# Reordered routing with paired bf16 one-hots and idle matmuls, and the last expert in parts with norms around its second tile

### What is the reference?

```python
x = layer_norm(ALPHA * x + mixer(x), ln1_g, ln1_b)
# experts: the best of 4 groups, then the best 2 of its 4 experts
g_idx = argmax(x @ w_rg + b_rg)
top_v, top_i = top_k(e_logits_of_group, 2)
top_w = softmax(top_v) * g_prob[g_idx]
gate = sum(one_hot(g_idx * 4 + top_i, 16) * top_w)
for e in range(16):
    y = y + gate[:, e:e+1] * ((silu(x @ w_gate[e]) * (x @ w_up[e])) @ w_down[e])
x = layer_norm(ALPHA * x + y, ln2_g, ln2_b)
```

### What was edited?

- **Routing.** Constants, keys and one-hots become bf16, with each per-row value stored twice, so that broadcast operands are read as adjacent pairs; `FAR` becomes 128, so that the key of the first tile stays small. The clearing of `Mb` and one cast move into the loop of the first norm; the spreading of the gates moves behind the first tile's one-hot and index; `lo_unit(0, 1)` moves ahead of the table's copy; TensorE reads the first expert's loop bounds ahead of the table's matmuls.
- **Idle matmuls.** `keep_warm` puts 7 matmuls at the start, and 22, 8 and 24 around the routing, whose results nobody reads.
- **The end.** Expert 15 is no longer part of the loop: its first tile, second tile and further tiles have procedures of their own on each engine. `sum_rows` is loaded back after the other experts' tiles have been added; norms 0 to 2 start after the first tile's work, and the others are placed between and behind the second tile's steps. The rows of both tiles of expert 15 are gathered (`own_rows`), added to, normed and stored by scattered stores after all row tiles. `last_alone` and `last_further` cover one tile and more than two.

The core of the diff:

```diff
-        ig = mx(P)
-        it = mx(NTAB)
+        bn = [wpool[:, 180 + 18 * q:192 + 18 * q].rearrange("p (h s) -> p h s", h=2) for q in range(3)]
+        mv = [wpool[:, 192 + 18 * q:194 + 18 * q] for q in range(3)]
+        sd = [wpool[:, 194 + 18 * q:195 + 18 * q] for q in range(3)]
+        rstd = [wpool[:, 195 + 18 * q:196 + 18 * q] for q in range(3)]
+        nmr = [wpool[:, 196 + 18 * q:197 + 18 * q] for q in range(3)]
+
+
+        def pairs_of(n):
+            return mx(n).bitcast(BF16).rearrange("p (i w) -> p i w", w=2)
+
+        ig, igf = (mx(P // 2).bitcast(BF16) for _ in range(2))
+        it = mx(NTAB // 2).bitcast(BF16)
         tokid = mx(NT + 1)
+        tokid2 = pairs_of(2 * NT)
+        tcol2, rlf2, slf2 = (pairs_of(2 * NT) for _ in range(3))
+        key2 = pairs_of(NT)
...
-        EARLY = 5
-        NORMS = list(range(EARLY)) + [NT, NT - 1] + list(range(EARLY, NT - 1))
-        LAST_AT = EARLY
+        NORMS = list(range(NT + 1))
 
         def norm_rows(k):
 
             return P if NORMS[k] == NT else rows_of(NORMS[k])
 
         def norm_row(k):
-            return (xg if NORMS[k] == NT else x1c[NORMS[k]])[0:norm_rows(k)]
+            return (own_rows[0] if NORMS[k] == NT else x1c[NORMS[k]])[0:norm_rows(k)]
 
         def normed(k):
-            b = 2 if k % 2 == 0 else 0
-            return PS[0:norm_rows(k), b:b + 2, :].rearrange("p b n -> p (b n)")
+            return PS[0:norm_rows(k), 2:4, :].rearrange("p b n -> p (b n)")
+
+        own_normed = PS[:, 2:4, :].rearrange("p b n -> p (b n)")
...
-        def expert_tiles(eng, tile):
-
-            eng.wait_ge(S("counts_ready"), 2)
-
-            def one(e, splits):
-                first, last = first_last(eng, e)
+        def expert_tiles(eng, tile_bounds, tile, last_first, last_second, last_alone, last_further):
+
+            if tile_bounds is None:
+                eng.wait_ge(S("counts_ready"), 2)
+
+            def one(e, splits, bounds=None):
+                first, last = bounds or first_last(eng, e)
                 with eng.If(first < last):
                     with eng.Fori(first, last) as t:
                         tile(t, e, False)
                 tile(last, e, splits)
-            with eng.Fori(0, NE - 1) as e:
+            if tile_bounds is not None:
+                one(0, True, tile_bounds)
+            with eng.Fori(0 if tile_bounds is None else 1, NE - 1) as e:
                 one(e, True)
-            one(NE - 1, None)
+
+            first, last = first_last(eng, NE - 1)
+            last_first(first)
+            with eng.If(first < last):
+                last_second(nc.s_assert_within(first + 1, 1, MAXT - 1, skip_runtime_bounds_check_because=
+                                               "first + 1 is at most the expert's last tile"))
+                with eng.If(first + 1 < last):
+                    with eng.Fori(1, last - first) as j:
+                        last_further(nc.s_assert_within(first + 1 + j, 1, MAXT - 1, skip_runtime_bounds_check_because=
+                                                        "first + 1 + j is at most the expert's last tile"), j)
+            with eng.Else():
+                last_alone(first)
...
+            def gather_own(t, h, j=None):
+                pool.tensor_copy(own_at[h].bitcast(U32), table[:, ds(t, 1)]).then_inc(S("own_index"), 1)
+                pool.wait_ge(S("own_index"), 1 if h == 0 else 2 * j + 3)
+                pool.tensor_tensor(own_at_sample[h].bitcast(I32), own_at[h].bitcast(I32), before_sample, ALU.add
+                                   ).then_inc(S("own_index"), 1)
+
+            def own_sums(h):
+                pool.indirect_dma_start(own_rows[h], None, acc_dram,
+                                        bass.IndirectOffsetOnAxis(ap=own_at[h].bitcast(U32), axis=0),
+                                        bounds_check=TOK - 1, oob_is_err=False).then_inc(S("own_rows_in"), 16)
+
+            def store_own(h):
+                for out, at, n in ((yp, own_at[h], SEQ), (ys, own_at_sample[h], NS)):
+                    pool.indirect_dma_start(out, bass.IndirectOffsetOnAxis(ap=at.bitcast(U32), axis=0), own_rows[h], None,
+                                            bounds_check=n - 1, oob_is_err=False).then_inc(S("own_stored"), 16)
+
+            def next_rows(t):
+                pool.wait_ge(S("xe_turned"), t + 2)
+                gather(t + 2)
+                pool.wait_ge(S("rows_in"), 16 * t + 48)
+                pool.wait_ge(S("gate_rows_in"), 16 * t + 48)
+                keep_gates(t + 2)
+                index(t + 3)
+
+            def last_first(t):
+                gather_own(t, 0)
                 pool.wait_ge(S("y_stored"), 16 * t + 16)
-                pool.tensor_copy(scat, table[:, ds(t, 1)]).then_inc(S("scatter_index"), 1)
-                pool.wait_ge(S("scatter_index"), t + 1)
                 pool.tensor_tensor(carrier[:, 2:3], epsc, epsc, ALU.add).then_inc(S("sums_ready"), 1)
-                pool.wait_ge(S("rows_in"), 16 * t + 32)
-                pool.wait_ge(S("gates_in"), t + 2)
+                pool.wait_ge(S("sums_ready"), 1)
+                pool.wait_ge(S("own_index"), 2)
+                wait_lo(pool, NE - 1, 4)
+                own_sums(0)
+                next_rows(t)
+                pool.wait_ge(S("ln2_rows"), 32)
...
+            def last_second(t):
+                gather_own(t, 1, 0)
+                pool.wait_ge(S("own_index"), 4)
+                own_sums(1)
+                for k in range(NT + 1):
+                    add_shift(k)
+                pool.wait_ge(S("out_ready"), NT + 1)
+                pool.wait_ge(S("early_stored"), 16 * NT)
+                store_own(0)
+                pool.wait_ge(S("own_ready"), 1)
+                store_own(1)
+                pool.wait_ge(S("own_stored"), 64)
...
+            def dev(k):
+                q, M = k % 2, norm_rows(k)
+                act.wait_ge(S("stats2"), k + 1)
+                act.activation(sd[q][0:M], mv[q][0:M, 1:2], ACT.Sqrt, bias=epso[0:M]).then_inc(S("stdev2"), 1)
+
+            def norm(k):
+                q, M = k % 2, norm_rows(k)
+                act.wait_ge(S("norm2"), 2 * (k + 1))
+                if k >= 1:
+                    act.wait_ge(S("out_scaled"), k)
+                act.activation(normed(k), norm_row(k), ACT.Identity, bias=nmr[q][0:M], scale=rstd[q][0:M]
+                               ).then_inc(S("out_normed"), 1)
...
+            def last_first(t):
+                tile(t, NE - 1, None)
+                act.activation(warm, epso, ACT.Sqrt).then_inc(S("tail_warm"), 1)
+                dev(0)
+                norm(0)
+                dev(1)
+                y_copy(t, NE - 1)
+                norm(1)
+                dev(2)
+
+            def last_second(t):
+                silu(t, 0)
+                norm(2)
+                he_hi(t, 0)
+                silu(t, 1)
+                dev(3)
+                he_hi(t, 1)
+                norm(3)
+                for k in range(4, NT + 1):
+                    dev(k)
+                    norm(k)
+                    if k == 5:
+                        y_copy(t, NE - 1, 0)
+                act.wait_ge(S("own_stats"), 1)
+                act.activation(sd[2], mv[2][:, 1:2], ACT.Sqrt, bias=epso).then_inc(S("own_dev"), 1)
+                act.wait_ge(S("own_scales"), 2)
+                act.wait_ge(S("out_scaled"), NT + 1)
+                act.activation(own_normed, own_rows[1], ACT.Identity, bias=nmr[2], scale=rstd[2]
+                               ).then_inc(S("own_normed"), 1)
...
+                if i == NT - 1:
+                    for lo in range(NS, P, 32):
+                        dve.memset(Mb[lo:lo + 32, NT - 1, :], 0.0).then_inc(S("choices"), 1)
+                    dve.wait_ge(S("route_consts"), 9)
+                    dve.tensor_copy(vc0[:, :, 0], tokid[:, 0:NT]).then_inc(S("first_values"), 1)
...
-            do(dve.tensor_tensor(Mb, flat[0], flat[1], ALU.add))
-            for lo in range(NS, P, 32):
-                dve.memset(Mb[lo:lo + 32, NT - 1, :], 0.0).then_inc(S("choices"), 1)
+            for at in ((slice(None), slice(0, NT - 1)), (slice(0, NS), slice(NT - 1, NT))):
+                dve.wait_ge(step.sem, step.n)
+                dve.tensor_tensor(Mb[at], flat[0][at], flat[1][at], ALU.add).then_inc(S("choices"), 1)
...
-            for k, out in enumerate((gate_rows, gate_part)):
+            def spread(k, out):
                 do(dve.tensor_tensor(out, flat[k], over(wgt[:, k], NE), ALU.mult))
-            dve.tensor_tensor(gate_rows, gate_rows, gate_part, ALU.add).then_inc(S("gates_spread"), 1)
 
             dve.wait_ge(S("ranked"), 1)
             rk = bank(7, NT * NE).rearrange("p (i e) -> p i e", i=NT)
-            do(dve.scalar_tensor_tensor(key0, Mb[:, :, 0], -float(FAR), rk[:, :, 0], ALU.mult, ALU.add))
-            dve.tensor_scalar(vc0[:, :, 1], key0, -1.0, pm, ALU.mult, ALU.add).then_inc(S("first_values"), 1)
-            dve.wait_ge(S("x1_ready"), NT)
```

(211 more changed lines are left out.)

177 lines of the change are left out of this document (60 added, 117 removed).

### What does the profiler show before the change?

How to read it: one execution, slowest core, us unless ns; L and a number is a source line. 1 busy time by engine, 2 the same in 40 slices (tenths; PEclk the granted TensorE clock), 3 DMA queues, 4 the chain that set the end, 5 groups by cost and what they waited for, 6 DMA issues and landing times.

```text
span 888.4 us, 12833 instructions
## 1 busy us (share of the span) xinstructions
PE 819.6 (92%) x4258; PEld 712.6 (80%) x4259; DVE 593.0 (67%) x737; ACT 442.0 (50%) x495; POOL 353.3 (40%) x315
## 2 busy tenths in 40 slices
PE   6999999999999999389999999999999999999930
PEld 6999999998788886278887878888888888888820
DVE  4099999966675564899888983139821541956287
ACT  5211232546632222538898884248923543857143
POOL 1423564472000000057765554236632442655354
PEclk9999999999999999589999999999999999999975
DMA  8211111103547321759999998239982473892466
GB/s 293 55 48 47 48 47 48 34 14 115 217 181 284 131 95 78 163 223 361 390 384 376 370 392 311 47 62 357 391 270 40 128 268 60 291 374 45 93 194 239
DMA packets 61502, 167.96 MB, mean 189 GB/s; under 512 B 8531, under 2 KB 27183, under 8 KB 57382
## 3 DMA queue, kind: packets, MB, share of 16 engines
q1 hardware_dynamic: 52406, 144.64, 44.2%
q0 software_dynamic: 9072, 23.01, 12.0%
HBM read 145.01 MB, written 28.83 MB: 196 GB/s over the span
## 4 chain that ended last, share of the span: by engine, by line
PE 83%; DVE 9%; DMA 5%; issue 2%; ACT 1%; SPq 0%; ACTq 0%; DVEq 0%
PE PS L1655 29%; PE PS L1408 20%; PE PS L1672 14%; PE PS L1587 10%; PE PS L1386 5%; DMA RAW<-in_w_up 4%; PE PS L1558 2%; DVE C L1160 2%; PE PS L1435 1%; PE PS L1475 1%; DVE BIG L344 1%; DVE RAW L1325 1%; PE PS L1539 1%; DVE BIG L403 1%; DMA F<-in_x_prompt 1%
## 5 line engine op out<-in xcount | busy, mean ns | idle before, releaser
L1655 PE MATMUL PS<-BIG,TH 128*128 128x512 f32 x1248 | 296.1, 393 | 1.7 <-issue 1.7
L1655 PEld LDWEIGHTS PS<-BIG,TH 128*128 128x128 f32 x1248 | 233.5, 189 | 49.6 <-issue 1.8
L1408 PE MATMUL PS<-BIG,WD 128*128 128x352 f32 x1080 | 177.3, 325 | 0.0
L1408 PEld LDWEIGHTS PS<-BIG,WD 128*128 128x128 f32 x1080 | 174.9, 188 | 0.9
L344 DVE TENSOR_TENSOR BIG<-RAW,BIG 128x2048 fp32r<-128x2048 f32 x64 | 145.0, 2288 | 21.9 <-ACT BIG L978 21.9
L1672 PE MATMUL PS<-WD,TH 128*128 128x512 f32 x624 | 155.7, 399 | 3.1 <-DVE TH L1362 3.1
L1672 PEld LDWEIGHTS PS<-WD,TH 128*128 128x128 f32 x624 | 113.6, 189 | 25.6 <-issue 3.2
L978 ACT ACTIVATE BIG<-RAW 128x2048 fp32r<-128x2048 f32 x64 | 119.2, 1908 | 18.4 <-PE PS L1587 7.9
L296 DVE SCALAR_TENSOR_TENSOR PS<-RAW,C,PS 128x512 f32<-128x512 f32 x174 | 115.3, 742 | 0.0
L1587 PE MATMUL PS<-BIG,WD 128*128 128x512 f32 (+1 forms) x432 | 100.6, 392 | 1.8 <-DVE BIG L403 1.8
L1587 PEld LDWEIGHTS PS<-BIG,WD 128*128 128x128 f32 (+1 forms) x432 | 76.7, 179 | 22.6 <-issue 1.3
(11 more groups left out here) (216 smaller groups left out, 878.6 us busy)
## 6 DMA issues: line engine op xcount, KB each, us to landing
RAW<-in_w_gate SPq DMA_DIRECT2D x64, 512.0 KB, 6.6
RAW<-in_w_up SPq DMA_DIRECT2D x64, 512.0 KB, 10.7
MIX<-in_w_down SPq DMA_DIRECT2D x32, 1024.0 KB, 11.0
F<-in_w_in SPq DMA_DIRECT2D x17, 512.0 KB, 4.0
F<-in_x_prompt SPq DMA_DIRECT2D x10, 512.0 KB, 4.7
x_rows<-F SPq DMA_DIRECT2D x9, 512.0 KB, 2.7
sum_rows<-F SPq DMA_DIRECT2D x9, 512.0 KB, 3.6
RAW<-in_w_out SPq DMA_DIRECT2D x4, 1024.0 KB, 6.3
```

What stands on the lines that cost most here:

```text
L1408: mm = pe.matmul(bank(3 * q + g, GRP), win[:, q, ws, c, :], xT[:, xs_, c, g * GRP:(g + 1) * GRP], start=(c == 0 and ws + xs_ == 0), stop=( ...
L1655: mm = pe.matmul(bank(h), xe[:, xs_, c, :], w, start=(c == 0 and xs_ + ws == 0), stop=(c == KD - 1 and xs_ == 1))
```

### How fast was the old version?

| | |
|---|---|
| median of 3 runs | 890.18 us (889.09 to 892.25) |
| the profiled execution, first to last instruction | 888.4 us |
| TensorE (PE) busy | 819.6 us (92%) |
| VectorE (DVE) busy | 593.0 us (67%) |
| ScalarE (ACT) busy | 442.0 us (50%) |
| GpSimd (POOL) busy | 353.3 us (40%) |
| chain that ended last, by engine | PE 83%, DVE 9%, DMA 5%, issue 2%, ACT 1% |

### Did it help?

The kernel needs nearly the same time, 0.45% more.

The changed kernel takes 894.65 us in the median (889.92 to 898.98, 8 runs), the kernel before 891.41 us in the same comparison (889.09 to 892.59, 8 runs): a ratio of 1.0045 (95% interval 1.0030 to 1.0061), that is 3 to 4 us slower, where 10 us faster were forecast. The profiled execution of the changed kernel took 898.98 us, 4.3 us more than its median, so the 8.9 us between the two spans (888.4 and 897.3 us) are more than the change costs as a rule.

A forecast was written before the change was run, and what follows sets the result against it. Two stretches were to change: the routing, where TensorE waits for VectorE, and the end, with VectorE's closing norms. The gains 4 + 0.5 + 5.5 = 10 us gave 880 us, likely 874.5 to 886.

The forecast's parts named there:

- The bound of the end, VectorE with its chain of norms: At the end, VectorE's norms, about 3 us for each of ten row tiles, start earlier; some 14 us move ahead.
- A gain of 5.5 us at the end, after about 7 us given back for a second row tile to add, norm and store: At the end, some 14 us moved ahead, less about 7 us and about 1.5 us given back: 5.5 us gained.
- The additions of the own rows beside GpSimd: At the end, a risk: both own-row additions take the 4.30 us that one took beside GpSimd before.
- The way to slower that was named: End: slow own-row additions, held-back second tile, waiting stores costing 8 us, pairs bringing nothing: about 894 us; slower 0.04.
- Pairs in bf16 make the one-hot compares about twice as fast: In the routing, compares on bf16 pairs, 2.63 us for two row one-hots before, give about 3 us with the others.
- Four us won in the routing, and won time reaches the end whole: Routing gains 4 us, kept to the end because TensorE is busy for 288.78 of 290 us in between.
- Idle matmuls: 0.5 us at the start, and warmer turns: At the kernel's start, idle matmuls were to gain 0.5 us.

### Why was the prediction wrong?

The forecast was 10 us faster (4 in the routing, 0.5 from the idle matmuls, 5.5 at the end), and the kernel became 3 to 4 us slower. The main cause of the measured loss is the end. With the end's changes alone the kernel took 892.97 us against 889.43 us before (ratio 1.0038), with the routing's changes alone 889.12 us (0.9995), and with both 1.0045 times the time before. So about 9 us of the shortfall of 13 us arose at the end (5.5 us forecast as gained, 3.5 us lost), and about 4 us in the routing and the idle matmuls (4.5 us forecast, 0.3 us gained). The changed end makes GpSimd the last engine at work: it issues four scattered stores, three of them after VectorE's last instruction, waits for them, and then closes its program with an instruction called a drain, which takes 7.34 us in which no engine and no DMA does anything. Before, GpSimd's drain ran beside the last stores of the sync engine and was over 0.2 us ahead of it. That this drain costs what it seems to was shown by itself: in the kernel before, with nothing changed but that GpSimd waits for the last stores, the time rose from 889.76 to 896.46 us. And with the four scattered stores replaced by two direct ones of the sync engine, which write to fixed rows and leave out putting the rows at their places, the changed kernel took 882.51 us, 6.9 us under the kernel before.

- **The bound of the end, VectorE with its chain of norms.** Right. The norms started ahead as forecast, beside the second tile of the last expert, and VectorE was done 44.1 us after that tile's first matmul instead of 50.9 us. Measured from that matmul the norms started 15.7 us earlier (some 14 us were forecast), and 8.9 us were given back up to VectorE's end (8.5 us were forecast for the second row tile, its store, the table loads and TensorE's waits together). The 3 us for each of ten row tiles were read low: VectorE needed 37.2 us for the ten before, 3.7 us each, the addition of the own rows included.
- **A gain of 5.5 us at the end, after about 7 us given back for a second row tile to add, norm and store.** Wrong, and this is the step that failed: up to VectorE's last instruction the sum was good, but it lacked a term for what follows. From VectorE's last instruction to the end it is 14.0 us where it was 3.3 us: about 4.7 us until the last scattered store is issued, 1.5 us until it has landed, 7.3 us of drain and 0.5 us of the rest. The 6.8 us that VectorE won stand against 10.7 us lost behind it, and 3.9 us of loss remain in the two traces (3.5 us in the medians of the end's changes alone). The sum ended at the stores and had nothing for GpSimd as the last engine: neither its one-by-one issue of the stores behind VectorE nor its drain.
- **The additions of the own rows beside GpSimd.** The way to slower that was named had these, with a second tile held back and with stores that wait for all others, and gave 894 us, nearly the 894.65 us measured. That the numbers agree is luck in part: the 8 us that it named for the end would have made 898 us out of 890. The additions took 4.35 and 3.26 us where the closing one of the same shape, with GpSimd not computing, took 1.23 us, so about 5 us were lost, and TensorE needed about 4 us more for the second tile (21.3 us instead of 17.1); but VectorE still came out 6.8 us ahead, and by themselves they would not have turned the sign. The late stores did cost time, but the drain was not named, and the pairs did bring something. The page SBUF — State Buffer of the Trainium skill, section "SBUF: two separate sides", says that a VectorE instruction with two SBUF inputs and a GpSimd instruction that reads SBUF block each other for a whole instruction. These rows agree with it: each of the two additions ended 1.1 us after the GpSimd addition beside it.
- **Pairs in bf16 make the one-hot compares about twice as fast.** Right: 2.63 us became 1.43 us for the two row one-hots. The page VectorE: DVE Perf Modes of the Trainium skill, section "Mode 2×_1P — pack two bf16 into one 32-bit read", has two 16-bit values to a read as the way in which such an instruction doubles its rate. The trace agrees with it (1.8 times as fast).
- **Four us won in the routing, and won time reaches the end whole.** The second half did not come about, and a term was missing here too. The 1.69 us of issue ahead of the first expert matmul were gone, as forecast. That matmul started 1.6 us earlier in the changed kernel's trace and 3.7 us earlier in that of the routing changes alone, but then TensorE waited 2.8 to 3.0 us for the rows of the second tile. The splitting of a weight unit had been moved ahead of the table on VectorE, and the gather of these rows, which needs the table, was issued 1.7 us later than before in the changed kernel and only 0.2 us earlier with the routing changes alone. With the splitting put back behind the table it was issued 3.6 us earlier than before and the wait was gone; the routing changes then took 888.14 us against 889.76 us (ratio 0.9983, 0.9969 to 0.9997). The reason that the prediction gave, TensorE busy for 288.78 of 290 us, was read from the stretch behind 520 us. Between 405 and 530 us the DMA engines are busy throughout with weights (377 GB/s in the window view of the kernel before), ScalarE waits there for a transfer (3.7 us in two waits) and TensorE for VectorE (3.1 us in three), so a gain could be evened out there. But in the profiled execution with the splitting put back TensorE was 3.7 us ahead at the turning of the second tile's rows (393.11 against 396.76 us) and 5.3 us ahead at the last expert's second tile (828.92 against 834.23 us): there the gain did reach the end. That execution was 3.5 us under the median of its runs, so what a usual one keeps, and where the rest goes, is open.
- **Idle matmuls: 0.5 us at the start, and warmer turns.** At the start nothing came of it: the first 16 turns took 3.65 us after and 3.41 us before, at a granted clock of 1.00 both times, the upper of its two levels (2.4 GHz). Around the routing TensorE was busy for 9.5 of the 10 us from 362 to 372 us instead of 1.1, and the granted clock there was 0.80 instead of 0.50, the lower level (1.2 GHz). The eight turns of the first rows took 1.57 us instead of 1.97. But between 380 and 390 us the clock was 0.68 in the changed kernel and 0.74 before, so the higher clock did not last into the first expert's matmuls. No run leaves the idle matmuls out alone, so their share isn't known.

### What carries over to other kernels?

Ask which engine does the last act, not only which one is the bottleneck: in this kernel GpSimd needs about 7 us from its last instruction or wait to the end of its program, so its work, scattered stores included, has to be over that much ahead of the others. The kernel before did that: its scattered store was issued 8 us ahead of the end, and the last stores were direct ones of the sync engine. No run tried the changed end with its scattered stores moved ahead. When work is moved ahead on a busy engine, look for the small result behind it that another engine waits for; here a 2.28 us splitting ahead of a table of 36 values per partition made TensorE wait 3 us a tile later. A stretch in which TensorE is busy all the time carries a gain through only if the gain gets to it: the stretch between has to be read as well.

### What did the runs show of the hardware?

GpSimd's closing drain was over 7.19 us after its last instruction in the kernel before, lasted 7338 ns in the changed kernel and in the one with the end's changes alone, 7177 ns in the kernel before with GpSimd waiting, and was over 7.03 us after an addition when there were no scattered stores at the end. So four scattered stores at the end made it at most 0.3 us longer than none. At the start of the program GpSimd's drain took 0.19 us. What it waits for at the end is open. The changed kernel's runs also lie further apart (889.92 to 898.98 us) than those of the kernel before (889.09 to 892.59 us); no run here explains that.
